# Product-key routing: 80 candidate pairs in place of 256, and an attention head's two exponentials issued together

### What is the reference?

```python
def peer(x, lp):                      # PEER_HEADS = 8, N_KEYS = 128, PEER_TOPK = 16
        ...
        qh = (xb @ w_q).reshape(PEER_BLOCK, PEER_HEADS, 2, PEER_HALF)
        sc = jnp.einsum('thpd,hpnd->thpn', qh, sub_keys).astype(F32)
        s1, i1 = lax.top_k(sc[:, :, 0], PEER_TOPK)
        s2, i2 = lax.top_k(sc[:, :, 1], PEER_TOPK)
        cand_s = (s1[..., :, None] + s2[..., None, :]).reshape(PEER_BLOCK, PEER_HEADS, PEER_TOPK * PEER_TOPK)
        cand_i = (i1[..., :, None] * N_KEYS + i2[..., None, :]).reshape(PEER_BLOCK, PEER_HEADS, PEER_TOPK * PEER_TOPK)
        top_s, pos = lax.top_k(cand_s, PEER_TOPK)
        eidx = jnp.take_along_axis(cand_i, pos, axis=-1)
        gate = jax.nn.softmax(top_s, axis=-1)
        u = jnp.take(u_tab, eidx, axis=0)
        act = jax.nn.gelu(jnp.einsum('thkd,td->thk', u, xb).astype(F32), approximate=False)
        coef = (gate * act).astype(xb.dtype)
        vv = jnp.take(v_tab, eidx, axis=0)
        return jnp.einsum('thk,thkd->td', coef, vv)

def diff_attn_core(...):              # 4 heads, two score maps of each
    ...
    p = jax.nn.softmax(jnp.where(visible, s + bias, -jnp.inf), axis=-1)
    attn = p[:, 0] - lam * p[:, 1]
```

### What was edited?

With both lists of 16 sorted, the pair (a, b) has (a+1)(b+1)-1 pairs that are at least as large, so the 16 largest sums lie among 80 pairs: row 0 with all 16 columns (places 0 to 15), rows 1 to 7 with columns 0 to 7 (places 16 to 71), rows 8 to 15 with column 0 (places 72 to 79). Three broadcast additions write these 80 sums per head in place of one that writes 256; the searches of L1894 to L1925 are unchanged in code and read the shorter view. A place found is turned back to 16a + b by `place + 8*max(place >> 3, 2) + 15*max(place, 72) - 1096` before it is split into a and b. The rest of the index work (L1940 on) stays at 16 by 16. In attention the two exponentials of a head, which stood at 5 and 5.5 of the head's scale (0.66 of a slot each), both stand at 5.

```diff
--- before.py
+++ after.py
@@ -35,6 +35,7 @@
 WREL = 384
 PH = 8
 TOPK = 16
+PAIRS = 80
 NSLOT = PH * TOPK
 FRONT = 4
 LAST = FRONT - 1
@@ -1318,8 +1319,8 @@
         def exponentials():
             for n in range(n_heads):
                 K = self.KW[self.tile(n)]
+                yield self.at(n, 5)
                 for j in range(2):
-                    yield self.at(n, 5 + j / 2)
                     k = self.place(n, j)
                     if j == 0:
                         act.wait_ge(s["max_ready"], n + 1)
@@ -1622,7 +1623,7 @@
     @staticmethod
     def sems(m):
         names = ("x1_in square mean root rstd h2a h2b h2_ready stored hT_psum hT_sb q_psum q_sb sc_psum sc_sb m1 i1 r1 m2 i2 cand "
-                 "c1 ci1 cr1 c2 ci2 split places fi oh1 oh2 e_sum idx_ready gsub gexp gsum ginv gate_ready key_in key_ps key_sb rows")
+                 "c1 ci1 cr1 c2 ci2 eighth single middle shifts pair first split places fi oh1 oh2 e_sum idx_ready gsub gexp gsum ginv gate_ready key_in key_ps key_sb rows")
         r = {n: m.sem("r_" + n) for n in names.split()}
         r.update((f"wq{b}", m.sem(f"r_wq{b}")) for b in range(4))
         return r
@@ -1834,7 +1835,7 @@
         LOW = -3e38
         flat = sc[:, :, :].rearrange("p n c -> p (n c)")
         cand = flat.rearrange("p (h a b) -> p h a b", h=PH, a=TOPK)
-        cv = flat.rearrange("p (h k) -> p h k", h=PH)
+        cv = flat[:, 0:PH * PAIRS].rearrange("p (h k) -> p h k", h=PH)
         c3 = flat.rearrange("p (s k) -> p s k", k=TOPK)
 
         def at(p):
@@ -1887,8 +1888,10 @@
         vv = v[:, :, :].rearrange("p (h two) k -> p h two k", two=2)
         yield at(83)
         dve.wait_ge(r["i2"], 4 * q + 4)
-        dve.tensor_tensor(cand, bc(vv[:, :, 0, :].unsqueeze(3), [P, PH, TOPK, TOPK]),
-                          bc(vv[:, :, 1, :].unsqueeze(2), [P, PH, TOPK, TOPK]), ALU.add).then_inc(r["cand"], 1)
+        dve.tensor_tensor(cv[:, :, 0:16], bc(vv[:, :, 0, 0:1], [P, PH, 16]), vv[:, :, 1, :], ALU.add)
+        dve.tensor_tensor(cv[:, :, 72:80], vv[:, :, 0, 8:16], bc(vv[:, :, 1, 0:1], [P, PH, 8]), ALU.add)
+        dve.tensor_tensor(cv[:, :, 16:72].rearrange("p h (a b) -> p h a b", b=8), bc(vv[:, :, 0, 1:8].unsqueeze(3), [P, PH, 7, 8]),
+                          bc(vv[:, :, 1, 0:8].unsqueeze(2), [P, PH, 7, 8]), ALU.add).then_inc(r["cand"], 1)
         yield at(85)
         dve.wait_ge(r["cand"], q + 1)
         for h in range(PH):
@@ -1929,8 +1932,20 @@
         dve.tensor_tensor(gt, tv[:, :, :], bc(tv[:, :, 0:1], [P, PH, TOPK]), ALU.subtract).then_inc(r["gsub"], 1)
         dve.wait_ge(r["ci2"], q + 1)
         tf = ti[:, :, :].rearrange("p h k -> p (h k)")
-        dve.tensor_scalar(self.ab[:, 0, :], tf, 4, None, ALU.logical_shift_right)
-        dve.tensor_scalar(self.ab[:, 1, :], tf, TOPK - 1, None, ALU.bitwise_and).then_inc(r["split"], 1)
+        at8, pair = self.ab[:, 0, :], self.ab[:, 1, :]
+        dve.tensor_scalar(at8, tf, 3, None, ALU.logical_shift_right).then_inc(r["eighth"], 1)
+        dve.tensor_scalar(self.abf[:, 1, :], tf, 72.0, 15.0, ALU.max, ALU.mult).then_inc(r["single"], 1)
+        dve.wait_ge(r["eighth"], q + 1)
+        dve.tensor_scalar(self.abf[:, 0, :], at8, 2.0, 8.0, ALU.max, ALU.mult).then_inc(r["middle"], 1)
+        dve.wait_ge(r["middle"], q + 1)
+        dve.wait_ge(r["single"], q + 1)
+        dve.tensor_tensor(self.abf[:, 0, :], self.abf[:, 0, :], self.abf[:, 1, :], ALU.add).then_inc(r["shifts"], 1)
+        dve.wait_ge(r["shifts"], q + 1)
+        dve.scalar_tensor_tensor(pair, tf, -1096.0, self.abf[:, 0, :], ALU.add, ALU.add).then_inc(r["pair"], 1)
+        dve.wait_ge(r["pair"], q + 1)
+        dve.tensor_scalar(self.ab[:, 0, :], pair, 4, None, ALU.logical_shift_right).then_inc(r["first"], 1)
+        dve.wait_ge(r["first"], q + 1)
+        dve.tensor_scalar(pair, pair, TOPK - 1, None, ALU.bitwise_and).then_inc(r["split"], 1)
         dve.tensor_copy(ixf[:, :, :], ix[:, :, :]).then_inc(r["fi"], 1)
         dve.wait_ge(r["split"], q + 1)
         dve.tensor_copy(self.abf[:, :, :], self.ab[:, :, :]).then_inc(r["places"], 1)
```

### Where does the old version spend its time?

The page is one execution under the profiler, slowest core; times in us unless marked ns, Lnnn a source line. Parts: engine busy times, 40 slices in busy tenths (PEclk is TensorE's granted clock), DMA queues, the critical chain, the costliest instruction groups (busy, mean ns, idle before and its releaser), DMA issues.

```text
span 4061.6 us, 37439 instructions
## 1 busy us (share of the span) xinstructions
PE 3220.1 (79%) x11159; PEld 1726.6 (43%) x11159; DVE 2525.4 (62%) x5289; ACT 1581.0 (39%) x4437; POOL 1190.2 (29%) x1161
## 2 busy tenths in 40 slices
PE   7989686788769887985677777588779779779876
PEld 2437453455346434662333444244235235225322
DVE  1327346398869557885666565846756855765664
ACT  2223241333337324543565542243343343343333
POOL 0013000333433223333322232233433433333342
PEclk9999798799979898997898888799999999999998
DMA  9232331998999789889876779699999999999997
GB/s 343 104 138 102 135 140 60 400 333 314 350 350 388 300 339 364 297 309 360 333 281 244 279 295 377 259 408 411 421 399 410 421 395 422 411 417 416 405 387 318
DMA packets 235072, 1303.38 MB, mean 321 GB/s; under 512 B 25861, under 2 KB 30237, under 8 KB 98682
## 3 DMA queue, kind: packets, MB, share of 16 engines
q0 software_dynamic: 156016, 1120.64, 69.6%
q1 hardware_dynamic: 75146, 170.27, 11.3%
q10 hardware_dynamic: 3712, 10.09, 0.7%
HBM read 1270.18 MB, written 35.05 MB: 321 GB/s over the span
## 4 chain that ended last, share of the span: by engine, by line
PE 34%; DMA 24%; DVE 12%; ACT 6%; issue 4%; SPq 1%; POOL 1%; DVEq 0%; ACTq 0%; POOLq 0%
DMA uvbuf<-in_peer_uv,idx 20%; PE PS L2173 18%; DVE uvbuf L2206 5%; PE PS L1820 4%; PE PS L2529 3%; PE PS L1495 2%; DMA uvbuf<-in_peer_uv,idx_s 1%; PE PS L1431 1%; PE PS L2526 1%; DMA wq<-in_peer_wq 1%; DVE yacc L2192 1%; PE PS L1467 1%; ACT sc L1327 1%; DMA ckeys<-rest_scratch 1%; PE PS L1806 1%
## 5 line engine op out<-in xcount | busy, mean ns | idle before, releaser
L2173 PE MATMUL PS<-uvbuf,diag 128*128 128x512 f32 x3620 | 1775.8, 626 | 347.3 <-ACT diag L2127 290.6
L2050 POOL DMA_INDIRECT uvbuf<-in_peer_uv,idx x1024 | 1084.5, 1059 | 2125.1 <-PE PS L2173 1893.1
L2173 PEld LDWEIGHTS PS<-uvbuf,diag 128*128 128x128 f32 x3620 | 670.7, 199 | 1201.9 <-ACT diag L2127 610.3
L2206 DVE SCALAR_TENSOR_TENSOR uvbuf<-uvbuf,PS 128x1024 f32<-128x1024 f32 x544 | 663.7, 1220 | 521.3 <-DMA uvbuf<-in_peer_uv,idx 464.1
L2206 DVE SCALAR_TENSOR_TENSOR uvbuf<-uvbuf,h2e 128x1024 f32<-128x1024 f32 x512 | 621.1, 1220 | 309.5 <-DMA uvbuf<-in_peer_uv,idx 308.0
L2120 ACT ACTIVATE dots<-dots 128x1 f32<-128x1 f32 x1056 | 213.3, 202 | 1482.6 <-DVE uvbuf L2206 1480.0
L2127 ACT ACTIVATE diag<-ident,dots 128x128 f32<-128x128 f32 x905 | 363.4, 402 | 94.1 <-PE PS L2173 66.0
L1820 PEld LDWEIGHTS PS<-h2T,wq 128*128 128x128 f32 x2304 | 292.2, 193 | 118.0 <-issue 105.3
L2122 ACT ACTIVATE dots<-dots,gate 128x1 f32<-128x1 f32 x1024 | 301.2, 294 | 33.3
L1820 PE MATMUL PS<-h2T,wq 128*128 128x128 f32 x2304 | 296.0, 277 | 20.2 <-ACT qhT L1765 7.4
L482 PE MATMUL PS<-w_in_sb,hT 128*128 128x512 f32 (+1 forms) x512 | 203.1, 556 | 3.7 <-DVE hT L507 2.7
(11 more groups left out here) (444 smaller groups left out, 3280.4 us busy)
## 6 DMA issues: line engine op xcount, KB each, us to landing
wq<-in_peer_wq SPq DMA_DIRECT2D x12, 2048.0 KB, 37.1
uvbuf<-in_peer_uv,idx POOLq DMA_INDIRECT x1024, 10.3
w_in_sb<-in_w_in SPq DMA_DIRECT2D x7, 2048.0 KB, 19.9
wst<-in_w_in SPq DMA_DIRECT2D x7, 2048.0 KB, 24.2
wada<-in_w_ada SPq DMA_DIRECT2D x5, 2048.0 KB, 15.2
wq<-in_w_ada SPq DMA_DIRECT2D x5, 2048.0 KB, 9.2
sh<-pre_scratch SPq DMA_DIRECT2D x12, 768.0 KB, 5.7
wout<-in_w_out SPq DMA_DIRECT2D x2, 4096.0 KB, 24.7
```

Source lines behind the costliest of these rows:

```text
L2050: pool.indirect_dma_start(out=g["uvbuf"][:, c % RING, :], out_offset=None, in_=d["peer_uv"], in_offset=bass.IndirectOffsetOnAxis(ap=at, ax ...
L2173: last = pe.matmul(PS[:, h, :], g["diag"][:, (at - 1) % DIAGS, :], g["uvbuf"][:, c % RING, D + h * 512:D + (h + 1) * 512], start=(n == 0), ...
L2206: dve.scalar_tensor_tensor(g["uvbuf"][:, c % RING, 0:D], g["uvbuf"][:, c % RING, 0:D], 1.0, h2, ALU.mult, ALU.mult, accum_out=g["dots"][:, ...
```

### How long did it take before?

| quantity | value |
|---|---|
| time, median of 3 runs (lowest to highest) | 4065.59 us (4060.08 to 4077.52) |
| the profiled execution's own time, and its span | 4063.33 us, 4061.6 us |
| busy: TensorE / VectorE / ScalarE / GpSimd | 3220.1 / 2525.4 / 1581.0 / 1190.2 us |
| chain that ended last: TensorE / DMA / VectorE / ScalarE / issue | 34 / 24 / 12 / 6 / 4% |
| largest terms of the chain | gathers of experts 20%, weighted sum (L2173) 18%, dot products (L2206) 5% |
| pair sums of a tile (L1890), 128x2048, x9 | 2287 ns each, 20.6 us in all |
| VectorE idle before L1601 in tile 0's searches, until output projection L1495 | 4.92 and 4.83 us |
| gathers of experts (1024), issue to landing | 10.3 us median |
| 2500 to 3000, 3000 to 3500 and 3500 to 4000 us: DMA share | 0.94, 1.00, 0.99 |

### What did the forecast say?

VectorE was taken to set the pace where tiles 1 to 3 search, and a DMA share of 0.99 to 1.00 to leave tiles 5 to 8 no gain. Savings of 15 + 6 + 12 = 33 us gave 4033 us, range 4010 to 4053.

### Faster or slower?

Change in run time: -1.2%.

The kernel after the change took 4018.82 us (median of 4 runs, 4014.88 to 4021.62) against 4067.62 us of the kernel before on the same chip: a ratio of 0.9881 with a 95% interval of 0.9864 to 0.9898, or 48.8 us less. The forecast was 4033 us.

A forecast was written before the change was run, and what follows sets the result against it.

The forecast's parts named there:

- tiles 1 to 3: In the three stretches where these tiles search, VectorE sets the pace; about 15 us saved in all.
- tile 4: Its search runs at DMA share 0.70 with VectorE busy 46.5 of 50 us; about 6 us saved.
- the attention stretch: Over 20 attention heads, fewer table loads save 23 us of ScalarE, counted as 12 us of kernel time.
- What the searches save per tile: On VectorE, 40 shorter searches save 7.3 us per tile; pair sums' 1.3 us is taken back by index operations.
- Tile 0 gains nothing: In the first tile's searches VectorE twice waits almost 5 us for the output projection, and longer index work follows: no gain.
- the cap: In tiles 1 to 3, TensorE's work leaves room for gains of only about 2.7, 5 and 7.3 us.
- Tiles 5 to 8 gain nothing: These tiles search under a DMA share of 0.99 to 1.00, so their shorter searches save nothing.
- The count: In attention, nine heads split by a GELU each cost an exponential and a GELU load of 1.28 us: 18 loads.
- the pricing: In attention, of 23 us of ScalarE loads 12 us count, as ScalarE is half busy and nothing saturated hides them.
- The rival, a slower kernel by delayed indices: Gathers take all slack, longer index chains delay each tile's indices, delayed GELUs starve TensorE: 4072 us; no separate chance given.

### Why the prediction held in its range, and which of its terms were too small

The kernel became 48.8 us faster (ratio 0.9881, interval 0.9864 to 0.9898), of which the searches over 80 pairs alone gave 27.8 us and the two exponentials back to back alone 24.0 us. The searches gained because VectorE is busy 98 to 99% of the time while tiles 1 to 4 search, and those slots shortened by 26.4 us in all; the exponentials gained because the attention head's next step on VectorE waits for the second of them, and that wait fell from 58.0 to 22.9 us. The forecast was 33 us, from three terms: tiles 1 to 3, tile 4 and the attention stretch. These are the right stretches, and each term was too small; measured in the traces they are 20.2, 7.4 and 20.6 us.

- **What the searches save per tile (forecast 7.3 us).** Right. A search over 80 entries takes 235 ns against 419, the pair sums 1.12 us against 2.29, and the place-to-pair arithmetic put about 1.3 us back (in tile 0 the start of the split to the first 128x2048 comparison took 2.10 us against 0.79). VectorE's busy time fell by 64.0 us over nine tiles, 7.1 each.

- **Tile 0 gains nothing.** Right: its routing stands ahead of the stream, and VectorE waits there for TensorE. VectorE waited 4.92 and 4.83 us for the output projection before and waits 9.72 and 7.76 us after, as these rows of VectorE's timeline of the kernel after show (start, duration, in brackets the idle time before and its releaser); the shorter searches only made the waits longer. The longer index work behind them ended tile 0's routing 1.0 us later than before (VectorE's write of the expert indices starts at 705.98 us against 704.95).

```profile
674.13 0.69 DVE L1602 TENSOR_TENSOR yat<-PS,g 128x512 f32<-128x512 f32 x1 [9.72 <-PE PS L1496]
...
686.41 0.69 DVE L1602 TENSOR_TENSOR yat<-PS,g 128x512 f32<-128x512 f32 x1 [7.76 <-PE PS L1496]
```

- **Tiles 1 to 3 (forecast 15 us, measured 20.2).** The step that failed is the cap: the gain of each tile was limited to the time in which TensorE had no work, 2.7, 5 and 7.3 us, which cut tiles 1 and 2 too low (tile 3's 7.3 us is its whole saving). It was read from windows of a fixed 50 us, which mixed search slots with their neighbours (47.28 us of TensorE in 862 to 912 us). Over the slots in which tile 1 searches, TensorE had 42.5 of 56.2 us of work, so the room was 13.7 us and no cap at 2.7 us. Those slots shortened by 6.2 us, tile 2's by 6.2 and tile 3's by 6.6, close to the 7.1 to 7.4 us that VectorE lost in them. TensorE is close behind, though: in tile 1's slots of the kernel after, the two largest terms of the chain that ended last are TensorE's, the weighted sum with 38% and the routing's matmuls with 29% (25% and 28% before), so a further cut of VectorE's work may bring less there.

- **Tile 4 (forecast 6 us, measured 7.4).** Right in kind, a little small: over its search slots VectorE was busy 55.5 of 56.6 us and lost 7.5 us, and nearly all of that came out.

- **Tiles 5 to 8 gain nothing, because the DMA engines set the pace.** Right, and shown: with the new searches in these four tiles alone, VectorE's work there fell by 27.4 us and the stretch took 1333.56 us against 1333.58, at a DMA share of 1.00; the whole kernel's ratio was 1.0003 (0.9988 to 1.0017).

- **The attention stretch (forecast 12 us, measured 20.6 in the trace, 24.0 by the run with this part alone).** The count was nearly right: nine heads lost an exponential load, and 17 of ScalarE's loads went (18 were forecast), 23.6 us of its busy time in this stretch. The step that failed is the pricing: half of ScalarE's 23 us of saved work was counted, because ScalarE was half busy. Most of the cost was a wait in a dependent chain, not work. ScalarE's timeline of one head of the kernel before in which an expert's GELU stood between the two exponentials (a split head):

```profile
2105.10 1.28 ACT L1327 ACT_TABLE_LOAD   x1
2106.39 1.04 ACT L1327 ACTIVATE sc<-sc,mx 128x896 f32<-128x896 f32 x1
2107.34 0.18 ACT L1327 ACTIVATION_READ_ACCUMULATOR sc<-sc,mx 128x1 f32 x1
2107.53 1.28 ACT L2120 ACT_TABLE_LOAD   x1
2108.83 0.20 ACT L2120 ACTIVATE dots<-dots 128x1 f32<-128x1 f32 x1
...
2110.09 1.28 ACT L1327 ACT_TABLE_LOAD   x1
2111.39 1.04 ACT L1327 ACTIVATE sc<-sc,mx 128x896 f32<-128x896 f32 x1
```

  From the first exponential's start to the second's are 5.0 us: 2.6 of them are the two table loads, 1.1 the first exponential with its read, and 1.3 the instructions of the GELU's slot and a copy for the attention. VectorE's timeline of the same head:

```profile
2112.56 0.17 DVE L1559 RECIPROCAL inv<-ls 128x2 f32<-128x2 f32 x1 [4.26 <-ACT sc L1327]
```

  In the kernel after, the same head's second exponential starts 1.04 us behind the first, and VectorE waits 0.29 us:

```profile
2082.37 1.04 ACT L1328 ACTIVATE sc<-sc,mx 128x896 f32<-128x896 f32 x1
2083.32 0.19 ACT L1328 ACTIVATION_READ_ACCUMULATOR sc<-sc,mx 128x1 f32 x1
2083.41 1.03 ACT L1328 ACTIVATE sc<-sc,mx 128x896 f32<-128x896 f32 x1
```

```profile
2084.57 0.17 DVE L1560 RECIPROCAL inv<-ls 128x2 f32<-128x2 f32 x1 [0.29 <-ACT sc L1328]
```

  With the exponentials together but all table loads put back behind them, ScalarE was as busy in this stretch as in the kernel before (267.25 against 266.83 us), and the stretch still took 15.2 us less; the whole kernel took 14.3 us less (ratio 0.9965, 0.9949 to 0.9981). So about 15 of the 21 us in the traces, or 14 of 24 us in the medians, come from the second exponential's place in the head's chain. The rest, 6 us in the traces and 10 in the medians, goes with the loads as ScalarE's time and the 20 one-column exponentials (3.9 us) that brought them back; it is known less well, as this stretch varied by 4.4 us between kernels in which nothing of it was changed.

- **The rival, a slower kernel by delayed indices.** The forecast's strongest way to a slower kernel was that gathers take up all slack while the longer index work delays each tile's indices. It did not happen: no stretch slowed by more than 2.8 us, while slots 128 to 352, whose code is the same in all, moved by up to 5.5 us from the kernel before.

What stays open: the three stretches of the forecast gained 48.2 us in the traces, and the others together gave 6.5 us back, which leaves the traces' 41.7 against the medians' 48.8; whether these 6.5 us are more than spread between executions is not shown. Slot 0 starts 2.7 us later, of which 1.0 is tile 0's longer index work and 1.7 a longer wait for the first gather; it moved by 8 us even where nothing ahead of it was changed. It is not separated either how much of the attention stretch's gain goes by TensorE's clock: with the exponentials alone moved together, the same 1143 matmuls took 7.6 us less there, at a mean granted clock of 0.89 against 0.87. With the loads put back it was 0.89 too, so the comparison of chain and loads does not hang on it.

### What carries over to other kernels?

Price a cut of an engine's work over the slots in which that work stands, not over round windows: where VectorE filled 98 to 99% of those slots, 6.2 to 7.4 us came out of each 7.1 to 7.5 us cut, and where the DMA share was 1.00 none did (27.4 us of VectorE work for 0.02 us). For an engine that is half busy, ask what waits for each result: two exponentials on which one VectorE step waits belong together, since the instructions of another stream between them, table loads included, lengthen that wait (58.0 us against 22.9 over 20 heads, of which 21.4 us came out of the stretch). An experiment that puts the removed work back beside the chain, and not into it, separates the two effects.

### What did the runs show of the hardware beyond what was expected?

No cost of ScalarE's table load beyond its own 1283 ns shows in these traces: in the rows of the split head the instructions before and behind a load stand within 0.02 us of it. In the attention stretch 17 loads fewer made ScalarE 23.6 us less busy, of which 17 times 1.283 us are 21.8. A search on VectorE takes 226 to 235 ns over 80 entries, 275 to 284 over 128 and 407 to 419 over 256. The line through 80 and 256 entries (1.05 ns an entry) leaves a fixed part of an estimated 144 to 151 ns, which is most of a search over 128 entries or fewer.
